# Three taps of a short causal convolution on ScalarE and VectorE instead of TensorE, and a second PSUM bank for one projection

## The diff under test

The three diagonal matmuls, their weights (L859) and the copy out of bank 5 (L674) are gone. ScalarE now multiplies the newest tap by its per-channel weight into tmpB, ahead of its copy of c for the next step; VectorE adds the other two taps with two scalar_tensor_tensor operations in place on tmpB, ahead of its c times h. The b projection writes bank 4 or bank 5 in turn and waits for the product two steps back, not one.

```diff
@@ TensorE
-                if m >= 1:
-                    pe.wait_ge(s_ya, m)
-                proj(banks[4], wring[(C_A + 3 * cc + 2) % NWR], xnT, NMETA + tg * 512, 512, s_bb)
-                pe.wait_ge(s_d3, cc + 1)
-                pe.wait_ge(s_ca, 5 * cc + tg + 2)
-                pe.wait_ge(s_cah, m + 1)
-                if m >= 1:
-                    pe.wait_ge(s_b3c, m)
-                for k in range(3):
-                    mm = pe.matmul(banks[5][:, :], diag3[cc % 2][:, k, :], ca_bf[m % 2][:, k:k + 512],
-                                   start=(k == 0), stop=(k == 2))
-                mm.then_inc(s_b3, 1)
+                if m >= 2:
+                    pe.wait_ge(s_ya, m - 1)
+                proj(banks[4 + m % 2], wring[(C_A + 3 * cc + 2) % NWR], xnT, NMETA + tg * 512, 512, s_bb)
@@ ScalarE
+        def tap(m):
+            act.wait_ge(s_ca, 5 * (m // NG) + m % NG + 2)
+            if m >= 1:
+                act.wait_ge(s_ya, m)
+            act.activation(out=tmpB[:, :], in_=ca_bf[m % 2][:, 2:514], func=AF.Copy,
+                           scale=parT[:, m // NG, 2:3]).then_inc(s_tap, 1)
             for tg in range(NG):
+                m = 4 * cc + tg
+                tap(m)
                 if tg + 1 < NG:
                     ch(cc, tg + 2)
-                m = 4 * cc + tg
                 if m == 0:
                     conv_out(15)
-                act.wait_ge(s_b3, m + 1)
-                if m >= 1:
-                    act.wait_ge(s_ya, m)
-                act.activation(out=tmpB[:, :], in_=banks[5][:, :], func=AF.Copy).then_inc(s_b3c, 1)
@@ VectorE
+        def taps(m):
+            dve.wait_ge(s_tap, m + 1)
+            dve.wait_ge(s_cah, m + 1)
+            dve.scalar_tensor_tensor(out=tmpB[:, :], in0=ca_bf[m % 2][:, 1:513], scalar=parT[:, m // NG, 1:2],
+                                     in1=tmpB[:, :], op0=ALU.mult, op1=ALU.add).then_inc(s_tap1, 1)
+            dve.wait_ge(s_tap1, m + 1)
+            dve.scalar_tensor_tensor(out=tmpB[:, :], in0=ca_bf[m % 2][:, 0:512], scalar=parT[:, m // NG, 0:1],
+                                     in1=tmpB[:, :], op0=ALU.mult, op1=ALU.add).then_inc(s_tap0, 1)
         for cc in range(4):
-            if cc >= 2:
-                dve.wait_ge(s_b3, 4 * (cc - 2) + 4)
-            dve.tensor_tensor(out=diag3[cc % 2][:, :, :], in0=ident_b[:, :].unsqueeze(1).broadcast_to([128, 3, 128]),
-                              in1=parT[:, cc, 0:3].unsqueeze(2).broadcast_to([128, 3, 128]),
-                              op=ALU.mult).then_inc(s_d3, 1)
             ch(cc, 0)
             ch(cc, 1)
             for tg in range(NG):
+                m = 4 * cc + tg
+                taps(m)
                 if tg + 1 < NG:
                     ch(cc, tg + 2)
-                m = 4 * cc + tg
-                dve.wait_ge(s_b3c, m + 1)
+                dve.wait_ge(s_tap0, m + 1)
                 dve.wait_ge(s_bb, m + 1)
-                dve.tensor_tensor(out=y[:, cc, tg * 512:(tg + 1) * 512], in0=banks[4][:, :],
+                dve.tensor_tensor(out=y[:, cc, tg * 512:(tg + 1) * 512], in0=banks[4 + m % 2][:, :],
                                   in1=tmpB[:, :], op=ALU.mult).then_inc(s_ya, 1)
```

More of the change, by code:

```diff
@@ L120, in build_nc @@
     ca_bf = [xn[i][:, 0:514] for i in range(2)]
-    diag3 = [xn[i][:, 514:898].rearrange("p (k e) -> p k e", k=3) for i in range(2)]
     m1.close()
@@ L156, in build_nc @@
     s_l1, s_l2 = sem("s_l1"), sem("s_l2")
-    s_bc, s_bh, s_bb, s_b3 = sem("s_bc"), sem("s_bh"), sem("s_bb"), sem("s_b3")
+    s_bc, s_bh, s_bb = sem("s_bc"), sem("s_bh"), sem("s_bb")
     s_mix, s_tr2 = sem("s_mix"), sem("s_tr2")
@@ L163, in build_nc @@
     s_mean, s_msq, s_lstd = sem("s_mean"), sem("s_msq"), sem("s_lstd")
-    s_cact, s_b3c, s_yb = sem("s_cact"), sem("s_b3c"), sem("s_yb")
+    s_cact, s_tap, s_yb = sem("s_cact"), sem("s_tap"), sem("s_yb")
     s_psq, s_pstd, s_fsq, s_fstd, s_silu = sem("s_psq"), sem("s_pstd"), sem("s_fsq"), sem("s_fstd"), sem("s_silu")
@@ L169, in build_nc @@
     s_glu, s_zs, s_zz = sem("s_glu"), sem("s_zs"), sem("s_zz")
-    s_var, s_rstd, s_d3, s_ca, s_cah, s_ya = (sem("s_var"), sem("s_rstd"), sem("s_d3"), sem("s_ca"), sem("s_cah"),
-                                              sem("s_ya"))
+    s_var, s_rstd, s_ca, s_cah, s_ya = sem("s_var"), sem("s_rstd"), sem("s_ca"), sem("s_cah"), sem("s_ya")
+    s_tap1, s_tap0 = sem("s_tap1"), sem("s_tap0")
     s_lsub, s_lmul = sem("s_lsub"), sem("s_lmul")
@@ L499, in pe_prog @@
                 pe.wait_ge(s_ya, 16)
-                pe.wait_ge(s_b3c, 16)
             for dh in range(2):
@@ L825, in ch @@
             if m >= 2:
-                dve.wait_ge(s_b3, m - 1)
+                dve.wait_ge(s_tap, m - 1)
+                dve.wait_ge(s_ya, m - 1)
                 dve.wait_ge(s_cah, m)
```

## What the kernel has to compute

```python
def mixer(xn, w_in, conv_a_w, conv_b_w, conv_b_bias, ln_b_gain, ln_b_bias, w_out):
    h = jnp.einsum("btd,de->bte", xn, w_in)
    b_gate, c_gate, h_a, glu_val, glu_gate = jnp.split(
        h, [W_A, 2 * W_A, 3 * W_A, 3 * W_A + W_B], axis=-1)
    y_a = b_gate * causal_depthwise_conv(c_gate * h_a, conv_a_w)      # width 3, 512 channels
    g = glu_val * jax.nn.sigmoid(glu_gate)
    z = causal_depthwise_conv(g, conv_b_w) + conv_b_bias.astype(g.dtype)   # width 31
    y_b = jax.nn.silu(layer_norm(z, ln_b_gain, ln_b_bias))
    y = jnp.concatenate([y_a, y_b], axis=-1)
    return jnp.einsum("bte,ed->btd", y, w_out)
```

## Baseline

| | |
|---|---|
| median of 3 runs | 791.35 us (789.44 to 905.67) |
| the profiled execution's own time | 792.66 us |
| its span, slowest core | 791.0 us (cores 781.8 to 791.0) |
| PE busy | 732.1 us, 93% |
| DVE busy | 273.0 us, 35% |
| ACT busy | 234.6 us, 30% |
| POOL busy | 95.8 us, 12% |
| chain that ended last | PE 84%, DMA 6%, DVE 4%, ACT 2% |

### Profiler output for the unedited kernel

How to read it: one execution, slowest core, us unless ns; L and a number is a source line. 1 busy time by engine, 2 the same in 40 slices (tenths; PEclk the granted TensorE clock), 3 DMA queues, 4 the chain that set the end, 5 groups by cost and what they waited for, 6 DMA issues and landing times.

```text
span 791.0 us, 11297 instructions; the slowest of 8 cores (781.8 to 791.0 us)
## 1 busy us (share of the span) xinstructions
PE 732.1 (93%) x3972; PEld 333.9 (42%) x3972; DVE 273.0 (35%) x451; ACT 234.6 (30%) x483; POOL 95.8 (12%) x171
## 2 busy tenths in 40 slices
PE   3787799998999898999999999998999999999996
PEld 1343344443443443444444444443444444444442
DVE  4236162245544784122112224444121221112222
ACT  4534533354235563211111132221211111112111
POOL 3401000011001323122221110000111111100000
PEclk9899899999999998999999999999999999999998
DMA  8968556255102999777775540111354444400111
GB/s 226 220 146 180 136 120 137 71 94 89 32 15 41 183 156 167 134 122 115 110 113 89 73 74 28 54 54 59 75 79 72 77 71 76 81 1 28 65 68 53
DMA packets 38535, 74.78 MB, mean 95 GB/s; under 512 B 4417, under 2 KB 14785, under 8 KB 38482
## 3 DMA queue, kind: packets, MB, share of 16 engines
q0 software_dynamic: 21600, 44.57, 35.1%
q1 hardware_dynamic: 16882, 29.50, 13.1%
HBM read 99.70 MB, written 10.53 MB: 139 GB/s over the span
## 4 chain that ended last, share of the span: by engine, by line
PE 84%; DMA 6%; DVE 4%; ACT 2%; issue 2%; SPq 1%; POOL 0%; DVEq 0%; ACTq 0%; POOLq 0%
PE bank L336 54%; PE bank L541 19%; PE bank L503 5%; PE bank L388 3%; DMA sb_w_out<-w_in 2%; DMA sb_g4mem<-gd 2%; DMA sb_y<-x 1%; PE bank L472 1%; PE bank L343 1%; DVE sb_h L889 1%; DVE sb_xn L728 1%; ACT sb_tmpB L674 0%; ACT sb_h L685 0%; SPq L311 0%; DVE sb_t_tok L889 0%
## 5 line engine op out<-in xcount | busy, mean ns | idle before, releaser
L336 PE MATMUL bank<-sb_xn2T,sb_wr 128*128 128x512 bf16 x1408 | 310.0, 384 | 6.4 <-DVE sb_h L889 3.3
L336 PEld LDWEIGHTS bank<-sb_xn2T,sb_wr 128*128 128x128 bf16 x1408 | 139.0, 99 | 177.1 <-issue 14.8
L541 PE MATMUL bank<-sb_w_down,sb_actb 128*128 128x512 bf16 x704 | 153.4, 379 | 1.9 <-DVE sb_actb L920 1.9
L920 DVE TENSOR_TENSOR sb_actb<-bank,sb_sring 128x512 bf16<-128x512 f32 x88 | 60.9, 692 | 249.7 <-PE bank L336 249.7
L712 ACT ACTIVATE sb_sring<-bank 128x512 f32<-128x512 f32 x88 | 52.5, 597 | 245.6 <-PE bank L336 245.6
L541 PEld LDWEIGHTS bank<-sb_w_down,sb_actb 128*128 128x128 bf16 x704 | 68.4, 98 | 83.8 <-issue 2.8
L336 PE MATMUL bank<-sb_xnT,sb_wr 128*128 128x512 bf16 (+1 forms) x448 | 87.9, 349 | 7.9 <-DVE sb_y L870 6.6
L336 PE MATMUL bank<-sb_xnT,sb_w_out 128*128 128x512 bf16 (+1 forms) x320 | 63.9, 353 | 8.6 <-DMA sb_w_out<-w_in 3.9
L336 PEld LDWEIGHTS bank<-sb_xnT,sb_wr 128*128 128x128 bf16 x448 | 38.3, 97 | 55.7 <-issue 13.4
L213 POOL DMA_DIRECT2D sb_wr<-w_gate x44 | 23.2, 528 | 296.2 <-PE bank L336 296.2
L503 PE MATMUL bank<-sb_w_out,sb_y 128*128 128x512 bf16 x256 | 56.9, 379 | 0.1
(11 more groups left out here) (87 smaller groups left out, 466.7 us busy)
## 6 DMA issues: line engine op xcount, KB each, us to landing
sb_wr<-w_gate POOLq DMA_DIRECT2D x44, 256.0 KB, 3.5
sb_wr<-w_up POOLq DMA_DIRECT2D x44, 256.0 KB, 4.7
sb_g4mem<-gd SPq DMA_DIRECT2D x64, 135.0 KB, 3.6
sb_y<-x SPq DMA_DIRECT2D x16, 512.0 KB, 10.5
sb_h<-x POOLq DMA_DIRECT2D x16, 512.0 KB, 6.9
out<-sb_h SPq DMA_DIRECT2D x16, 512.0 KB, 2.6
sb_w_down<-w_down POOLq DMA_DIRECT2D x22, 256.0 KB, 5.6
sb_wr<-w_in POOLq DMA_DIRECT2D x12, 256.0 KB, 6.0
```

What stands on the lines that cost most here:

```text
L336: mm = pe.matmul(bank[:, 0:ncol], w[:, k, :], src[:, k, col0:col0 + ncol], start=(k == 0), stop=(k == KD - 1))
L541: mm = pe.matmul(banks[2 * (j % 3) + dh][:, :], actb[:, f, j * 128:(j + 1) * 128], w_down[:, f, dh * 512:(dh + 1) * 512], start=(f == 0), ...
L920: dve.tensor_tensor(out=actb[:, f, t2 * 512:(t2 + 1) * 512], in0=banks[4 + n % 4][:, :], in1=sring[n % 2][:, :], op=ALU.mult).then_inc(s_a ...
```

## On the chip

The kernel now needs 2.1% more time.

| | before | after |
|---|---|---|
| median | 792.05 us | 806.9 us |
| ratio of after to before | | 1.0209, 95% interval 1.0182 to 1.0237 |
| profiled execution, its own time | 792.66 us | 807.83 us |
| its span, slowest core | 791.0 us | 806.2 us |
| mean granted TensorE clock, slowest core | 0.980 | 0.967 |

The change made the kernel 2.1% slower, between 1.8 and 2.4%.

The account below looks back on a forecast made before the run. TensorE was taken to bound the stage: at most 10.6 + 6.6 = 17.2 us off, but a new ScalarE and VectorE loop turns most into waits, leaving a net 2 us: 789 us, range 779 to 798.

Parts of the forecast that it names:

- What the change takes away: On TensorE: diagonal matmuls, 10.6 us of its sequence, plus 6.6 us waiting for the product, at most 17.2 us off.
- What it puts there: ScalarE and VectorE: a loop from product to next product, 5.9 us, about 1.4 us more with a second LayerNorm piece.
- above the new 5.3 and near the old step: From step 4 on: loop average over 6 us exceeds TensorE's new 5.3 us step, so most gain turns into waits.
- The few us of steps 0 to 3: First four steps, with the free start of the output projection: they keep a few us of the gain.
- Two-bank slack: Faster end: slack and idle times overlap engines better, TensorE stays the limit, nearly all 17.2 us off, near 775 us.
- the early start of the output projection: After the steps: its first two tiles can cover the last products, helping keep a few us of gain.
- The slower end that was named: Loop costs 7 us or more a step, c times h and projections late; 12 steps, near 803 us; slower chance 0.04.

## Afterwards

### Why the prediction was wrong

The forecast was 789 us, between 779 and 798 us, and a change within 2%. Measured were 806.9 us and a ratio of 1.0209. A step below runs from one product b times convolution to the next, 16 in all, four to a channel block; the boundary steps are those that cross from the second to the third block and from the third to the fourth, and the three blocks of nine steps inside are the second to the fourth.

**The main cause.** ScalarE's tap stands behind the LayerNorm's Silu in its engine's program, and this closes a loop through ScalarE and VectorE that sets the pace in place of TensorE. The nine steps inside the three later blocks took 59.6 us for 49.1 us before, which is 10.5 of the 15.2 us between the two profiled executions. (The first of the nine, 8.66 us, has the last of the LayerNorm's statistics in it too.) With the tap ahead of the Silu, and the same work on every engine, the kernel took 786.4 us for 806.9 us, and the nine steps 46.6 us.

**What the change takes away.** The 48 diagonal matmuls and TensorE's wait for the product were put at 17.2 us at most. TensorE lost that work, and with both ScalarE's taps and its copies of c for the next block put ahead of the Silu, the stage was 10.4 us shorter than before.

**What it puts there.** The prediction named a loop through product, LayerNorm subtraction and multiplication, Silu, ScalarE's tap and VectorE's two taps, and read 5.9 us for it from the starts in the trace of the kernel before, and 1.4 us more with a second piece. Measured: 5.97 and 7.36 us. The mechanism was right and the sum right to 0.1 us, with some luck in its terms: from tap to first added tap it took 0.88 us where 0.77 was put, from the first to the second 0.85 for 0.79, to c times h 0.67 for 0.60, and the last term 0.67 for 0.8. The tap needs c times h and the product of the step before, not the Silu; it waited because its engine takes its instructions in order. The Trainium skill says the same of ScalarE, VectorE and GpSimd in "PSUM — Partial Sum Buffer", section "Engine vs sequencer instructions": their queues are strict FIFO. The trace agrees: the tap starts 0.72 us after the Silu, while its last other input, the product before, had started 2.9 us earlier.

**The step that failed: "above the new 5.3 and near the old step".** It set the mean of the new loop, 6.4 us, beside the mean of the old steps, 6.3 us (69.3 us for the eleven from product 4 to product 15), and took the two to be worth the same. The old mean has block boundaries in it, where TensorE projects c and h of two token groups and of the meta tokens for the next block, not of one group: 10.1 us there, 5.3 us in each of the three steps inside (15.97 us). The new loop sets the pace only inside the blocks, 18.9 us for three steps, and the boundary is added to it, 11.3 and 11.6 us where the loop alone would take 5.9. It does not hide behind the loop, because the third c projection of a block waits for ScalarE's copy of the first, and that copy too stands behind the last Silu of the block before. Taken block by block, the forecast's own figures (nine steps inside at 5.9 us, 1.4 us more in the three of them with a second piece, and the boundaries as before) would have given 57.3 us inside the three blocks for the 49.1 us measured before: 8.2 us more, which makes some 800 us, above the range, if nothing is set against it.

**The few us of steps 0 to 3.** The prediction let steps 0 to 3 keep a few us of gain, with the start of the output projection. The first four steps took 26.67 us, for 26.65 before: nothing was kept. ScalarE's tap stands behind the LayerNorm's statistics there (a table load of 1.28 us and two operations of 0.63 us ahead of it in the second step, which took 7.80 us for 6.30 before). No run moved the tap ahead of them, so that this is the reason is read from the timeline and not shown by an edit.

**TensorE's clock, which the sum left out.** TensorE idled 8.1 and 6.3 us at the boundaries and 5.1 us in the output projection. The 24 projections behind the first two then took 8.0 and 8.3 us and not 5.3, and two output tiles 8.7 us and not 7.0: 7.3 us lost to the lower clock in those three places. The granted clock was 1.00 through the whole stage in the kernel before, and the prediction had no term for it. With matmuls put into the two boundary waits, the second boundary fell from 11.57 to 8.66 us, and the first to 8.66 us in the five cores where the clock held (11.3 us in the slowest core of the changed kernel). Both are less than the 10.1 us before the change, so all that the boundaries lost against the kernel before is the clock's. The Trainium skill, "TensorE: Matmul & The Clock Gate", section "Part 1: The HAM clock gate", gives two levels, 1.2 and 2.4 GHz, the lower one after idling. This trace agrees in kind: granted 1.00 before the waits, means of 0.64 to 0.81 after them.

**"Two-bank slack", named as the way to a faster end.** It went the other way. The second bank lets TensorE run ahead inside a block and start the output projection early, and then it stands still in one long stretch. With one bank the changed kernel took 797.6 us, 1.0072 of the kernel before; the pace inside the blocks was the same, the boundaries and the output projection were faster. With ScalarE's order mended the second bank saves 4 us of the stage. The expected few us from the early start of the output projection did not come: that stretch became 1.9 us longer.

**The slower end that was named,** 803 us from loops of 7 us or more and late projections: the projections were late, but only at the boundaries, and the loops inside were as forecast. And 803 us is twelve steps at a full 1 us more than before, where 7 us is only 0.7 us above the old mean of 6.3 us, which gives some 800 us.

What stays open: with one bank the stretch behind the stage is 2.8 us shorter in the slowest core, and the lower clock of two output tiles accounts for some 1.7 us of it. No run tried the tap ahead of the statistics in the first block. In the output projection the price of the clock is taken from the durations, not from an edit. And 806.9 us and 786.4 us come from two sets of runs, in which the kernel before took 792.05 and 787.6 us (the latter one time); the parts from the first product to the FFN, 17.8 us apart in the mean of the eight cores, are the firmer measure of what the order cost.

### What to carry to other kernels

Before moving work to an engine with idle time, write down the closed loop that it joins, with every instruction that stands between in that engine's program, needed or not, and count it stage by stage against the steps it runs in, never against a mean that has boundaries in it. A new instruction belongs ahead of in-order work that waits for another engine: here that placement alone was worth some 18 us. More buffering for the engine that used to lead is of use only while it still leads; otherwise it gathers its waits into one, and here the matmuls behind that one ran in part at the lower clock (24 of them in 8.0 us for 5.3).

### What the runs showed of the hardware

- TensorE's clock was at its lower level for a part of the next matmuls after waits of 8.1, 6.3 and 5.1 us, in all eight cores. After one of 2.9 us that 24 back-to-back matmuls preceded, it fell in three cores (granted 0.75 in the 6 us behind it in the slowest) and stayed at 1.00 in five; after one of 2.4 to 2.5 us in the first block of the changed kernel it fell in one core of eight. After one of 1.1 us it stayed at 1.00 in all eight.
- A scalar_tensor_tensor of VectorE over 128 x 512, bf16 and fp32 in and fp32 out, took 0.75 us, a tensor_tensor 0.69 us. A dependent one started 0.85 us after the first, where a dependent tensor_tensor started 0.79 us after. ScalarE's tap out of SBUF took 0.71 us, the copy out of PSUM that it replaced 0.60 us.
- The same loop repeated within 0.03 us on all eight cores and in all kernels that left it alone (18.87 to 18.90 us for the three steps inside the third block), while the boundary steps varied with the clock from 9.93 to 11.59 us between cores of one execution.
